# Two Strassen stages inside the down projection of a SwiGLU layer

### What is the reference?

```python
def swiglu(h, w_gate_up, w_down):
    gu = h @ w_gate_up
    g, u = gu[..., :D_FF], gu[..., D_FF:]
    return (jax.nn.silu(g) * u) @ w_down
...
        h = h + swiglu(rms_norm(h, g_ffn[l]), w_gate_up[l], w_down[l])
    return rms_norm(h, g_final)
```

### What does the change do?

Of the 44 contraction tiles of the down projection, tiles 4 to 19 and 24 to 39 go through two Strassen stages of 8 blocks (256 output columns each); tiles 0 to 3, 20 to 23 and 40 to 43 stay classic, in three parts of 16 steps. During the first two classic parts four quadrants of hidden tiles (1 MB each) are reloaded, summed and split for the stage that follows. Results of the first two classic parts and of both stages are copied to SBUF and added to the spilled residual in DRAM by accumulating DMAs of GpSimd's queue; the last part is added to the residual in SBUF, as before. The core of the diff:

```diff
+CK = 4
+SK = 16
+DB = 8
...
+        down = [Stage(KT + BLOCKS + DB * i, DB, 0, ffn_snap, G_DOWN + 4 * i + 3, B_DOWN + 4 * CK * (i + 1), 4 + 12 * i, *regions(B, A),
+                      ([s_both[3], s_both[1], s_both[2], s_both[0]], s_both)[i], *ffn_slots, *block_sems) for i in range(2)]
...
+            def quad_load(i, n):
+
+                st = (ffn, *down)[i]
+                h0, e, t2 = (CK + SK) * i + CK, n % 2, n // 2
+                sp.wait_ge(ffn.used, st.number(("P1", "P2", "P6", "P4")[n], st.blocks - 1) + 2)
+                for p in range(2):
+                    sp.wait_ge(s_hsp[p], 16 * ((h0 + SK) // 2))
+                dst = raw_21 if n == 2 else quad_forms(i, (0, 2, None, 5)[n])[0]
+                src = hid_dram[h0:h0 + SK].rearrange("(k e) p (t n) -> e t p k n", e=2, t=2)[e, t2]
+                sp.dma_start(dst, src).then_inc(s_qld[n], 16)
...
+            for i in range(3):
+                for p in range(RAW):
+                    down_load(i, p)
+                for k in range(CK):
+                    act_load(CK * i + k)
...
+                for n in (0, 2, 1, 3):
+                    quad_load(i, n)
+                for p in range(RAW, 8):
+                    down_load(i, p)
+                    if p == 5:
+                        for q in (1, 0, 2, 3):
+                            down_block_load(i, 1, q)
+                for q in range(4):
+                    down_block_load(i, 0, q)
+                for b in range(2, DB):
+                    for q in (1, 0, 2, 3):
+                        down_block_load(i, b, q)
...
+            def group_added(u, c):
+
+                pool.wait_ge(s_freed, 4 * (G_DOWN + (u // 12) * 4 + c) + 4)
+                for g, t in enumerate((gate_t, up_t)):
+                    pool.dma_start(acc_dram[c][:, 2 * g:2 * g + 2, :], t[:, u % 2, :, :], accum_op=ALU.add).then_inc(s_add[u % 2], 16)
+
+            def block_added(st, b):
+
+                pool.wait_ge(st.gf, st.base + b + 1)
+                pool.dma_start(acc_dram[b // 2][:, 2 * (b % 2), :], gate_t[:, b % 2, 0, :], accum_op=ALU.add).then_inc(s_add[b % 2], 16)
+                pool.wait_ge(st.uf, st.base + b + 1)
+                pool.dma_start(acc_dram[b // 2][:, 2 * (b % 2) + 1, :], up_t[:, b % 2, 0, :], accum_op=ALU.add).then_inc(s_add[b % 2], 16)
...
-            for hh in range(2):
+            for i in range(3):
                 for c in range(4):
...
+                    g = G_DOWN + 4 * i + c
+                    free = blocks_freed((ffn, *down)[i], c) if c < 2 else freed(g)
+                    for k in range(CK):
+                        wait_block(B_DOWN + CK * (4 * i + c), 0, None, k)
                         if c == 0:
...
+                            pe.wait_ge(s_alo, CK * i + k + 1)
+                        act = act_place(CK * i + k)
+                        columns(banks(g), k, CK, act[:, 0, :], act[:, 1, :], wait_bank=free)
+                if i < 2:
+                    products(down[i])
...
+            def form_hi(i, n):
+
+                if n in (0, 2, 5):
+                    act.wait_ge(s_qld[{0: 0, 2: 1, 5: 3}[n]], 16 * (i + 2))
+                else:
+                    act.wait_ge(s_dsum, 4 * i + {1: 1, 4: 2, 3: 3, 6: 4}[n])
...
+                src, hi_, _ = quad_forms(i, n)
+                nc.scalar.activation(hi_, src, ACT.Copy).then_inc(s_dhi, 1)
...
+            FORMS = {7: 0, 8: 1, 9: 2, 10: 3, 12: 4, 13: 5}
+
+            def classic_part(i, n):
+
+                hi(B_DOWN + CK * (4 * i + n // CK), G_DOWN + 4 * i + n // CK, n % CK)
+                if i < 2 and n in FORMS:
+                    form_hi(i, FORMS[n])
+                if i < 2 and n % CK == CK - 1 and n >= 2 * CK - 1:
+                    for j in range(4):
+                        group_out(i, n // CK - 1, j)
...
                 if st is ffn:
                     dve.wait_ge(s_upp, b + 3)
+                elif st in down:
+                    dve.wait_ge(s_add[b % 2], 32 * ((st.unit + b) // 2))
...
+            def quad_sums(i, step):
+
+                s1, s2, s3 = d_sums[i]
+                a11, a12, a22 = (quad_forms(i, n)[0] for n in (0, 2, 5))
+                if step == 0:
+                    dve.wait_ge(down[i].used, 14 * down[i].base)
+                    for n in (2, 3, 0, 1):
+                        dve.wait_ge(s_qld[n], 16 * (i + 2))
+                    nc.vector.tensor_tensor(s1, raw_21, a22, ALU.subtract).then_inc(s_dsum, 1)
+                    nc.vector.tensor_tensor(s3, a11, raw_21, ALU.subtract).then_inc(s_dsum, 1)
+                else:
+                    dve.wait_ge(s_dsum, 4 * i + 1)
+                    nc.vector.tensor_tensor(s2, s1, a11, ALU.subtract).then_inc(s_dsum, 1)
+                    dve.wait_ge(s_dsum, 4 * i + 3)
+                    nc.vector.tensor_tensor(d_sum4, a12, s2, ALU.add).then_inc(s_dsum, 1)
+
+            def form_lo(i, n):
+
+                dve.wait_ge(s_dhi, 7 * i + {0: 1, 1: 2, 2: 3, 3: 4, 4: 5, 5: 6, 6: 7}[n])
+                src, hi_, lo_ = quad_forms(i, n)
+                nc.vector.tensor_tensor(lo_, src, hi_, ALU.subtract).then_inc(s_dlo, 1)
+
+            FORMS = {8: 0, 9: 1, 10: 2, 11: 3, 13: 4, 14: 5}
+
+            def classic_part(i, n):
+
+                lo(B_DOWN + CK * (4 * i + n // CK), 0, None, n % CK)
+                if i < 2 and n in (5, 6):
+                    quad_sums(i, n - 5)
+                if i < 2 and n in FORMS:
+                    form_lo(i, FORMS[n])
```

More of the change, by code:

```diff
@@ L48 @@
 HT = FF // P
-HH = HT // 2
+CK = 4
+SK = 16
+DB = 8
 EPS = 1e-6
@@ L86 @@
 G_DOWN = G_U0 + 1
-G_LAST = G_DOWN + 4
+G_LAST = G_DOWN + 8
 RAW = 4
@@ L128 @@
     last_group: int
+    next_index: int
+    unit: int
     reg_a: list
@@ L233, in build @@
         up_t = at("up_t", 120 * KB, [P, 2, 2, SEQ])
+        acc_end = at("acc_end", 144 * KB, [P, KT, SEQ])
+        raw_21 = at("raw_21", 144 * KB, [P, KP, 2, TH])[:, :, 0, :]
         gfin = at("gfin", 176 * KB, [P, D])
@@ L298, in merged_place, with act_place, act_tile, evicted @@
             return mrg_t[:, (k + KP) % KT, :, :]
[L300 to L305, removed]
+        def act_place(i):
+            return s_res[:, (0, 12, 0)[i // CK] + i % CK, :, :]
+        def act_tile(i):
+            return (CK + SK) * (i // CK) + i % CK
+        def evicted(n, j):
+            return (gate_t, up_t)[j // 2][:, n % 2, j % 2, :]
         hid_dram = nc.dram_tensor("hidden_spilled", [HT, P, SEQ], F32, kind="Internal").ap()
@@ L336, in regions @@
                     for pair in ((X[0], X[3]), (X[1], Y[0]), (X[2], Y[1]))]
-        s_x = [sem(f"x_loaded{t}") for t in range(TT)]
+        s_x = [sem(f"x_rows_then_hidden_quads_loaded{t}") for t in range(TT)]
         s_prow = sem("gains_loaded")
@@ L418, in build, with quad_forms @@
                       sem("up_first_half_out"), sem("up_second_half_out"), sem("up_joined")]
-        mix = Stage(0, KT, 4, mix_snap, G_OPROJ + 7, *regions(A, B), m_both,
+        mix = Stage(0, KT, 4, mix_snap, G_OPROJ + 7, B_WOUT, 0, *regions(A, B), m_both,
                     *mix_slots, *block_sems)
-        ffn = Stage(KT, BLOCKS, 0, ffn_snap, G_U0, *regions(B, A), s_both,
+        ffn = Stage(KT, BLOCKS, 0, ffn_snap, G_U0, B_DOWN, 0, *regions(B, A), s_both,
                     *ffn_slots, *block_sems)
+        down = [Stage(KT + BLOCKS + DB * i, DB, 0, ffn_snap, G_DOWN + 4 * i + 3, B_DOWN + 4 * CK * (i + 1), 4 + 12 * i, *regions(B, A),
+                      ([s_both[3], s_both[1], s_both[2], s_both[0]], s_both)[i], *ffn_slots, *block_sems) for i in range(2)]
+        d_sums = [([s_f_[3], s_f_[1], s_f_[2]], [s_f_[0], s_f_[1], s_f_[2]])[i] for i in range(2)]
+        d_sum4 = tile4[:, :, :].rearrange("p k (a n) -> p (k a) n", a=2)
+        def quad_forms(i, n):
+            own = ((0, 0), None, (0, 1), None, None, (1, 1), None)[n]
+            if own:
+                both = h_both[:, own[0], :, :].rearrange("p (k e) n -> p e k n", e=2)[:, own[1], :, :]
+                return both[:, :, TH:SEQ].bitcast(F32), both[:, :, 0:TH], both[:, :, TH:SEQ]
+            m = {1: 0, 3: 1, 4: 2, 6: 3}[n]
+            both = down[i].sums[m]
+            return d_sum4 if n == 6 else d_sums[i][m], both[:, :, 0, :], both[:, :, 1, :]
+        s_qld = s_x
+        s_dsum = sem("hidden_sums_ready")
+        s_dhi = sem("hidden_forms_hi_ready")
+        s_dlo = sem("hidden_forms_lo_ready")
+        s_add = [sem(f"residual_added{i}") for i in range(2)]
         s_xsum = sem("x_summed")
@@ L443, in build @@
         s_hsp = [sem(f"hidden_spilled{i}") for i in range(2)]
-        s_hld = [sem(f"hidden_loaded{i}") for i in range(8)]
+        s_hld = [sem(f"hidden_loaded{i}") for i in range(CK)]
         s_fT = sem("final_transposed")
@@ new lines, in act_load @@
+            def act_load(i):
+                st = (ffn, *down)[i // CK]
+                sp.wait_ge(ffn.used, st.number("Q5", st.blocks - 1) + 2)
+                for p in range(2):
```

(229 more changed lines are left out.)

45 lines of the change are left out of this document (15 added, 30 removed).

### What does the profiler show before the change?

How to read it: one execution, slowest core, us unless ns; L and a number is a source line. 1 busy time by engine, 2 the same in 40 slices (tenths; PEclk the granted TensorE clock), 3 DMA queues, 4 the chain that set the end, 5 groups by cost and what they waited for, 6 DMA issues and landing times.

```text
span 2649.0 us, 35447 instructions
## 1 busy us (share of the span) xinstructions
PE 2625.9 (99%) x13393; PEld 2243.3 (85%) x13393; DVE 1858.1 (70%) x3163; ACT 1222.7 (46%) x2275; POOL 56.0 (2%) x106
## 2 busy tenths in 40 slices
PE   8999999999999999999999999999999999999998
PEld 7888788888888888888888888888888888888887
DVE  5557876755999964457889999999999973234334
ACT  6335553434555543345655555555555542233221
POOL 0000000000000000000000000000000000000000
PEclk9999999999999999999999999999999999999999
DMA  6332222545445473233444343443434463343222
GB/s 232 95 95 81 72 80 83 194 145 164 143 140 166 132 276 110 96 105 121 149 116 135 116 134 110 122 129 116 133 111 121 131 222 135 124 143 120 96 99 92
DMA packets 331933, 343.18 MB, mean 130 GB/s; under 512 B 11420, under 2 KB 240884, under 8 KB 329204
## 3 DMA queue, kind: packets, MB, share of 16 engines
q1 hardware_dynamic: 320756, 292.68, 35.4%
q0 software_dynamic: 11008, 48.24, 4.7%
HBM read 304.17 MB, written 36.70 MB: 129 GB/s over the span
## 4 chain that ended last, share of the span: by engine, by line
PE 98%; DVE 1%; ACT 0%; issue 0%; DMA 0%; DVEq 0%; ACTq 0%
PE bank L936 27%; PE bank L702 16%; PE bank L703 16%; PE bank L704 16%; PE bank L947 14%; PE bank L717 2%; PE bank L719 2%; PE bank L718 2%; PE bank L823 0%; PE bank L756 0%; DVE y_out L2474 0%; PE bank L1051 0%; PE bank L1023 0%; PE bank L811 0%; PE bank L837 0%
## 5 line engine op out<-in xcount | busy, mean ns | idle before, releaser
L1666 DVE TENSOR_TENSOR w_lo<-raw,w_hi 128x512 fp32r<-128x512 f32 x352 | 243.7, 692 | 478.3 <-ACT w_hi L1130 477.5
L1130 ACT ACTIVATE w_hi<-raw 128x512 fp32r<-128x512 f32 x352 | 222.3, 631 | 584.7 <-PE bank L704 580.1
L702 PE MATMUL bank<-h_both,w_hi 128*128 128x512 f32 x864 | 340.9, 395 | 0.3 <-DVE v_c L1828 0.3
L703 PE MATMUL bank<-h_both,w_hi 128*128 128x512 f32 x864 | 336.9, 390 | 0.0
L704 PE MATMUL bank<-h_both,w_lo 128*128 128x512 f32 x864 | 336.6, 390 | 0.0
L1945 DVE TENSOR_TENSOR w_lo<-braw,w_hi 128x512 fp32r<-128x512 f32 x392 | 251.3, 684 | 9.5 <-ACT w_hi L1308 9.5
L1668 DVE SCALAR_TENSOR_TENSOR w_lo<-raw,par,w_hi 128x512 fp32r<-128x512 f32 x208 | 155.2, 750 | 144.0 <-ACT w_hi L1130 142.9
L1130 ACT ACTIVATE w_hi<-raw,par 128x512 fp32r<-128x512 f32 x208 | 149.3, 721 | 194.9 <-PE bank L704 123.3
L1308 ACT ACTIVATE w_hi<-braw 128x512 fp32r<-128x512 f32 x392 | 222.3, 625 | 34.2 <-PE bank L947 16.1
L704 PEld LDWEIGHTS bank<-h_both,w_lo 128*128 128x128 f32 x864 | 162.2, 188 | 34.9
L702 PEld LDWEIGHTS bank<-h_both,w_hi 128*128 128x128 f32 x864 | 162.3, 188 | 32.5 <-issue 0.5
(11 more groups left out here) (289 smaller groups left out, 5343.9 us busy)
## 6 DMA issues: line engine op xcount, KB each, us to landing
braw<-in_w_gate_up_dram SPq DMA_DIRECT2D x160, 512.0 KB, 5.2
raw<-in_w_down_dram SPq DMA_DIRECT2D x88, 512.0 KB, 3.6
raw<-in_w_in_dram SPq DMA_DIRECT2D x80, 512.0 KB, 3.5
braw<-in_w_in_dram SPq DMA_DIRECT2D x64, 512.0 KB, 5.0
raw<-in_w_out_dram SPq DMA_DIRECT2D x32, 512.0 KB, 3.6
hidden_spilled<-up_t POOLq DMA_DIRECT2D x44, 256.0 KB, 5.7
raw<-in_w_attn_o_dram SPq DMA_DIRECT2D x16, 512.0 KB, 3.7
raw<-in_w_conv_o_dram SPq DMA_DIRECT2D x16, 512.0 KB, 3.7
```

The costliest lines, as they stand in the source:

```text
L702: pe.matmul(o_, w_hi[:, s, c], hi, start=(k == 0), stop=False)
L703: pe.matmul(o_, w_hi[:, s, c], lo, start=False, stop=False)
L1130: nc.scalar.activation(w_hi[:, s, :], raw[:, n % RAW, (b0 + k) % 2, :], ACT.Copy, scale=sc).then_inc(s_hi, 1)
L1666: nc.vector.tensor_tensor(w_lo[:, s, :], src, w_hi[:, s, :], ALU.subtract).then_inc(s_lo, 1)
```

### How long did it take before?

| what | before |
|---|---|
| time, median of 3 | 2650.07 us |
| span of the profiled execution | 2649.0 us |
| TensorE busy (PE) | 2625.9 us, 99% |
| VectorE busy (DVE) | 1858.1 us, 70% |
| ScalarE busy (ACT) | 1222.7 us, 46% |
| GpSimd busy (POOL) | 56.0 us, 2% |
| DMA | 343.18 MB, mean 130 GB/s |
| chain that ended last | PE 98%, DVE 1% |

### Did it help?

The edit saved 1.3% of the run time.

| | before | after |
|---|---|---|
| time, median | 2650.07 us (three runs) | 2615.11 us (2613.81 to 2618.17, four runs) |
| span of the profiled execution | 2649.0 us | 2616.0 us |
| TensorE busy | 2625.9 us | 2592.6 us |
| VectorE busy | 1858.1 us | 2048.8 us |
| DMA | 343.18 MB | 360.02 MB |

The ratio of the times, on the same chip, is 0.9867 with a 95% interval of 0.9853 to 0.9881. That is some 35 us less. The execution that was profiled after took 2618.17 us, the longest of the four, so its span lies above the median.

What follows compares the result with a forecast made beforehand. TensorE was taken to set the pace: 2650 - 36 = 2614 us at best, plus 2 us of waits in each of the first two classic parts, gave 2618 us, with a range of 2611 to 2636 us.

Steps and rivals of the forecast that it cites:

- TensorE's time per block: Down projection: 16 Strassen blocks at 19.5 us in place of 21.75 us, 312 us for 348 us, 36 us less of TensorE.
- The allowance for the two classic parts: First two classic parts of the down projection: 2 us of waits in each, and nothing at the end of the kernel.
- VectorE's operations on 2,048 columns: In a classic part: 28 us at most (10 x 4 x 0.69) beside 14 us of other work, nearly filling its 43.5 us.
- the strongest way in which the change ends slower: Strassen blocks: accumulating DMAs needing over 24 us a pair would cost each block over 2.3 us, 2655 us; chance of slower 0.06.
- a chain that I had counted as mostly off the path: Classic parts: added loads, sums and splits of quadrants were taken as mostly off the path, with 2 us of waits allowed.
- must land before the sums: Classic parts: 4 MB of quadrants must land before the sums, half a megabyte taking 5.2 us, issued as the stage ahead ends.

### Why was the prediction right?

**The main cause is TensorE's time per block, and it came as forecast.** A Strassen block covers 16 contraction tiles by 256 columns in 19.5 us where the classic form takes 21.75 us: seven half-size products in place of eight, which is 56 matmuls of 512 columns and 56 of 256 in place of 96 of 512. Sixteen blocks were to give 36 us. In the classic down projection TensorE was busy 478.50 of 478.50 us, so only less work of TensorE could make it shorter. The down projection fell from 478.5 to 444.1 us, by 34.4 us, and the kernel by about 35 us (2650.07 to 2615.11 us). With one of the two stages put back to the classic form the kernel took 2632.45 us: half of the gain for half of the blocks, and no wait of TensorE in the down projection.

**TensorE did set the pace of a block.** With three of four narrow matmuls of the two stages left out, and all splits, sums, copies and waits kept, the kernel took 2574.26 us. A block then took 16.3 us with VectorE busy 98% of it. So VectorE's splits, sums and copies of a block fit under TensorE's 19.5 us with some 3.2 us to spare.

**The allowance for the two classic parts was too large.** I had set aside 2 us of waits in each of the two parts that prepare a stage, 4 us in all; the trace has 0.5 us. What I had priced too high there are VectorE's operations on 2,048 columns: reckoned as four of 512 (4 x 0.69 = 2.76 us) and measured at 2.28 us. VectorE was busy 37.8 us of the 43.5 us of the first part, where I had reckoned 42 us. That this is why the waits stayed small is argued, not tested. Nor do the runs, which spread over 4 us, settle the 3 us between 2618 and 2615 us: the down projection fell by 1.6 us less than the 36 us, and the trace shows 0.5 us of that as a wait.

**The way to a slower kernel was not the one that I named.** I named the accumulating DMAs into DRAM as the strongest way in which the change ends slower. A half of a block's results lands in 5.5 us, against some 22 us, by my estimate from a block's 19.5 us, until its buffer is wanted again, and with plain stores in their place the kernel took 2614.11 us, no different. The thin place was a chain that I had counted as mostly off the path: four quadrants loaded, summed and split during a classic part of 43.5 us. It ended 0.5 us late in the second part. The prediction never worked out when this chain ends, so that its 2 us were enough was partly luck. With the quadrants' loads moved behind six other loads of the same queue, and nothing else changed, the kernel took 2654.81 us, and all of the gain was gone. The sums came 18.6 and 21.0 us later and the two parts grew by 16.9 and 20.5 us, so there are about 2 us of room at most. VectorE runs in program order, and with the sums waiting for the quadrants it could not split the next weights: TensorE stood for 14.1 and 17.6 us. My sentence that the loads "must land before the sums" was the right concern, but I gave it 2 us and no rival.

The order of issue decided it. SyncE issues loads in program order. With the six loads ahead of the quadrants, the last quadrant was issued 13.5 us after the first part began, where the kernel after issued it 2.6 us before. The Trainium skill, "DMA: Bandwidth & Descriptors", section "Two DMAs through the same engine are not ordered", adds that descriptors in one queue of one DMA engine start in order, while their writes may end in another. The runs agree as far as they go: the quadrants that were issued later were summed later by 18.6 and 21.0 us. The order inside a DMA engine is not shown by them.

**The spans differ by 33.0 us and the windows by 34.4 us** because the profiled execution after was 1.5 us behind before the down projection began (2151.0 against 2149.5 us). That part of the kernel is unchanged; the last section has the reason.

### What carries over to other kernels?

When one engine sets the pace and the new form needs less of it, take the gain from measured stages that already use the form; here the 19.5 us a block of the earlier stage held in the new ones. Then ask of every engine what is left under that pace (here VectorE's limit was 16.3 us a block), and of every chain that must end by a given moment how many microseconds of room it has, not only how busy its engines are. Where loads share one queue, those that start the longest chain have to be issued first: here the same loads in another order cost 39.7 us, more than the whole change gave.

### What did the runs show of the hardware?

- Issuing a load is not always cheap. SyncE took 0.36 us for a quadrant's load in the kernel after and 2.74 us when six other loads, 3 MB, had been issued right ahead of the quadrants (medians). The DMA share was near 1.0 around the issue in both (0.96 and 1.09 from 2136 to 2150 us in the kernel after, 0.92 in the first 16.3 us of the part in the other), so a full DMA share alone does not slow the issue; what does is not shown. I had expected 8 to 10 us of delay from the move; with the slow issue it was 18.6 to 21.0 us.
- TensorE's granted clock fell to its lower level, 1.2 GHz, in a wait of 14.1 us (0.50 from 2170 to 2175 us). In the window of 4.8 us behind the wait its mean was 0.55, and then 1.00 again. The Trainium skill, "TensorE: Matmul & The Clock Gate", section "What's actually happening", puts it as the array being throttled by default and released by activity, which agrees with that row. The part grew by 16.9 us for a wait of 14.1 us. The 12 matmuls of the window would have taken 2.7 us at the pace of a classic part (192 in 43.5 us), so the low clock cost some 2 us of the other 2.8 us, by my estimate.
- The same happens at the start of the kernel in some executions. Between 15 and 20 us of the span the clock was 1.00 before and 0.69 after, with 23 and 16 matmuls in that window, behind some 2.5 us in which TensorE had next to nothing to do. Windows of 12 to 15 us and 15 to 20 us in the kernel before, then after:

```profile
12.00:15.00 3.00, 0.50 (x2) 0.49 (x3) 3.00 (x6) 3.00 (x6) 0.00 (x0) 1.00 0.99 402
15.00:20.00 5.00, 5.00 (x23) 4.10 (x22) 2.84 (x5) 3.35 (x5) 0.00 (x0) 1.00 0.90 323
```

```profile
12.00:15.00 3.00, 0.44 (x4) 0.23 (x2) 2.82 (x5) 3.00 (x7) 0.00 (x0) 0.95 0.99 401
15.00:20.00 5.00, 5.00 (x16) 3.98 (x17) 2.47 (x4) 1.87 (x3) 0.00 (x0) 0.69 0.84 288
```

The code there is the same in both, so this is a difference between executions: of the four experiments two show 0.66 and 0.73 in that window and two 1.00. The first matmul of the loop that most classic products use starts at 154.7 us before (line L704) and 156.5 us after (line L787): 1.8 us behind, about the gap between spans and windows above.
